# Hybrid convolution and latent-attention block on eight cores: the block finish on VectorE, a new order of scores, projections and value products, and later norm sums

## What was changed

The two passes of every block finish move from GpSimd to VectorE, behind the eviction of its row sums. In a step's scores the first tile is finished before the second begins, and the second tile starts with its rotary part. The units and early output products of a step stand ahead of its value products. In the opening, the norm sums move from the last pass to behind the first token group of the first convolution tile; VectorE's last additions, the split of the sum of squares and the inversions move behind the end of the opening, and the weights of the first two convolution tiles are scaled ahead of the inversions.

```diff
--- before.py
+++ after.py
@@ -253,8 +253,8 @@
         self.units = [(j, k0, k1) for k0, k1 in PASSES for j in range(2 * NF)]
         self.last_unit = {s: max(u for u in range(len(self.units)) if u % NU == s) for s in range(NU)}
         m = (2 * NF - self.J) * self.NG
-        self.nrm_bank = ((NP - 1) * m + (9 - self.J) * self.NG) % 8
-        self.conv_bank = (NP * m + self.NG + 1) % 8
+        self.conv_bank = NP * m % 8
+        self.nrm_bank = (NP * m + 1) % 8
 
 
         M0 = Z_P + max(8 * n * NF, 38 * KB + 16 * n)
...
@@ -668,22 +668,25 @@
                 for kc in range(k0, k1):
                     product(p, j, g, b_, kc)
                 C.nb += 1
-            if p == NP - 1 and j == 8:
-                hi, lo = C.sq0[0][:, 0, :], C.sq0[0][:, 1, :]
-                pe.wait_ge(*V.of("lo"))
-                for g in range(NG):
-                    b_ = C.nb % 8
-                    C.nb += 1
-                    a, b = C.GRP[g]
-                    take(b_, (A, ("rb", g)))
-                    pe_mm(pe, C.cut(b_, g), C.ones16[:, :], hi[:, a:b], True, False)
-                    pe_mm(pe, C.cut(b_, g), C.ones16[:, :], lo[:, a:b], False, True).then_inc(*T(("nrm", g)))
-                hb = C.nb % 8
-                C.nb += 1
-                take(hb, (A, ("rb", NG)))
-                for c in range(8):
-                    m = pe_mm(pe, C.psum[:, hb, 0:2], C.ones16[:, :], C.hsq[:, 2 * c:2 * c + 2], c == 0, c == 7)
-                m.then_inc(*T(("nrm", NG)))
+
+
+def pe_norms(C, pe, take):
+    T, V, A, NG = C.T, C.V, C.A, C.NG
+    hi, lo = C.sq0[0][:, 0, :], C.sq0[0][:, 1, :]
+    pe.wait_ge(*V.of("lo"))
+    for g in range(NG):
+        b_ = C.nb % 8
+        C.nb += 1
+        a, b = C.GRP[g]
+        take(b_, (A, ("rb", g)))
+        pe_mm(pe, C.cut(b_, g), C.ones16[:, :], hi[:, a:b], True, False)
+        pe_mm(pe, C.cut(b_, g), C.ones16[:, :], lo[:, a:b], False, True).then_inc(*T(("nrm", g)))
+    hb = C.nb % 8
+    C.nb += 1
+    take(hb, (A, ("rb", NG)))
+    for c in range(8):
+        m = pe_mm(pe, C.psum[:, hb, 0:2], C.ones16[:, :], C.hsq[:, 2 * c:2 * c + 2], c == 0, c == 7)
+    m.then_inc(*T(("nrm", NG)))
 
 
 def pe_project(C, pe, take, i, halo):
@@ -703,6 +706,8 @@
                 m.then_inc(*T(("pw", i, kc // 8), ("pj", i, g) if kc == 31 else None))
             elif kc == 31:
                 m.then_inc(*T(("pj", i, g)))
+        if i == 12 and g == 0:
+            pe_norms(C, pe, take)
 
 
 def pe_conv(C, pe, take):
...
@@ -859,19 +864,33 @@
     a, b = C.GRP[g]
     for h in range(2):
         pe.wait_ge(*V.of("q", p, g, h))
-    for i, (j, off, m1) in enumerate(ti):
+    r_ = C.QR[p % 2]
+
+    def plain(i):
+        j, off, m1 = ti[i]
         k_ = C.chunk(p, j // 4)
         k0 = j % 4 * 128
         for h in range(2):
-            take(2 * i + h, (A, ("exp", x, i)))
             pe.wait_ge(*A.of("k", p, j // 4, h))
-            pe_mm(pe, C.psum[:, 2 * i + h, off:b - a], k_[:, h, k0:k0 + 128], C.QN[p % 2][:, h, a + off:b], True, False)
+            m = pe_mm(pe, C.psum[:, 2 * i + h, off:b - a], k_[:, h, k0:k0 + 128], C.QN[p % 2][:, h, a + off:b], i == 0, i == 1)
+        return m
+
+    def rotary(i):
+        j, off, m1 = ti[i]
+        k_ = C.K2[:, j * 128:j * 128 + 128]
+        pe_half(C, pe, C.psum[:, 2 * i, off:b - a], k_, r_[:, a + off:b], 0, i == 1)
+        return pe_half(C, pe, C.psum[:, 2 * i + 1, off:b - a], k_, r_[:, a + off:b], 64, i == 1)
+
+    take(0, (A, ("exp", x, 0)))
+    take(1, (A, ("exp", x, 0)))
+    plain(0)
     pe.wait_ge(*P.of("r", p, g))
-    r_ = C.QR[p % 2]
-    for i, (j, off, m1) in enumerate(ti):
-        k_ = C.K2[:, j * 128:j * 128 + 128]
-        pe_half(C, pe, C.psum[:, 2 * i, off:b - a], k_, r_[:, a + off:b], 0, False)
-        pe_half(C, pe, C.psum[:, 2 * i + 1, off:b - a], k_, r_[:, a + off:b], 64, False).then_inc(*T(("qk", x, i)))
+    rotary(0).then_inc(*T(("qk", x, 0)))
+    if len(ti) > 1:
+        take(2, (A, ("exp", x, 1)))
+        take(3, (A, ("exp", x, 1)))
+        rotary(1)
+        plain(1).then_inc(*T(("qk", x, 1)))
 
 
 def pe_values(C, pe, take, x):
@@ -903,11 +922,11 @@
     for x in range(C.NS):
         if x + 1 < C.NS:
             pe_scores(C, pe, take, x + 1)
-        pe_values(C, pe, take, x)
         for u in C.units_at[x]:
             pe_unit(C, pe, take, u)
         for kg, d, g in C.early_at.get(x, ()):
             pe_a(C, pe, take, 0, kg, d, g)
+        pe_values(C, pe, take, x)
 
 
 def pe_a(C, pe, take, r, kg, d, g):
@@ -1047,15 +1066,14 @@
                 act.wait_ge(*C.hraw_in.of("all"))
                 act.e.activation(out=C.hsq[:, :], in_=C.hraw[:, :, :].rearrange("p k t -> p (k t)"),
                                  func=AF.Square, scale=1.0).then_inc(*A("hsq"))
-            if p == NP - 1 and j == 8:
-                act.wait_ge(*T.of("nrm", C.NG - 1))
-                for g in range(C.NG):
-                    c0, c1 = C.cols(g)
-                    act.e.activation(out=C.RB[:, c0:c1], in_=C.cut(C.nrm_bank + g & 7, g), func=AF.Sqrt,
-                                     scale=1.0 / D, bias=C.EPSA).then_inc(*A(("rb", g)))
-                act.wait_ge(*T.of("nrm", C.NG))
-                act.e.activation(out=C.RB[:, 30:32], in_=C.psum[:, C.nrm_bank + C.NG & 7, 0:2], func=AF.Sqrt,
-                                 scale=1.0 / D, bias=C.EPSA).then_inc(*A(("rb", C.NG)))
+    act.wait_ge(*T.of("nrm", C.NG - 1))
+    for g in range(C.NG):
+        c0, c1 = C.cols(g)
+        act.e.activation(out=C.RB[:, c0:c1], in_=C.cut(C.nrm_bank + g & 7, g), func=AF.Sqrt,
+                         scale=1.0 / D, bias=C.EPSA).then_inc(*A(("rb", g)))
+    act.wait_ge(*T.of("nrm", C.NG))
+    act.e.activation(out=C.RB[:, 30:32], in_=C.psum[:, C.nrm_bank + C.NG & 7, 0:2], func=AF.Sqrt,
+                     scale=1.0 / D, bias=C.EPSA).then_inc(*A(("rb", C.NG)))
 
 
 def act_conv(C, act):
...
@@ -1322,34 +1340,31 @@
             if p < NP - 1:
                 continue
             if j == 7:
-                squares("rest")
                 dve.wait_ge(*C.hraw_in.of("all"))
                 dve.e.tensor_copy(out=C.XG[:, :, 30:32], in_=C.hraw[:, :, :]).then_inc(*V("halo"))
-                dve.wait_ge(*A.of("hsq"))
-                for m in (32, 16):
-                    dve_tt(dve, C.hsq[:, 0:m], C.hsq[:, 0:m], C.hsq[:, m:2 * m], ALU.add).then_inc(*V("hsq"))
-                    dve.wait_ge(*V.now())
-                hi, lo = s0_[:, 0, :], s0_[:, 1, :]
-                dve.e.tensor_copy(out=hi, in_=C.acc[:, :]).then_inc(*V("hi"))
-                dve.wait_ge(*V.of("hi"))
-                dve_tt(dve, lo, C.acc[:, :], hi, ALU.subtract).then_inc(*V("lo"))
-            if j == 8:
-                banks += NG + 1
-            if j > 8:
-                q_ = C.n // 3
-                if j == 9:
-                    dve.wait_ge(*A.of("rb", NG))
-                invert(32 + q_ * (j - 9), 32 + q_ * (j - 8) if j < 11 else C.n2)
             if j == 9:
-                invert(30, 32)
                 dve.wait_ge(*C.const_in[0].of("all"))
                 dve.e.tensor_copy(out=C.id16[:, :], in_=C.idst[:, :]).then_inc(*V("id16"))
             if j == 10:
                 dve_weights(C, dve, 48)
                 dve_weights(C, dve, 49)
+    squares("rest")
     dve_weights(C, dve, 50)
     dve_weights(C, dve, 51)
+    hi, lo = s0_[:, 0, :], s0_[:, 1, :]
+    dve.wait_ge(*V.now())
+    dve.e.tensor_copy(out=hi, in_=C.acc[:, :]).then_inc(*V("hi"))
+    dve.wait_ge(*A.of("hsq"))
+    for m in (32, 16):
+        dve_tt(dve, C.hsq[:, 0:m], C.hsq[:, 0:m], C.hsq[:, m:2 * m], ALU.add).then_inc(*V("hsq"))
+        dve.wait_ge(*V.now())
+    dve_tt(dve, lo, C.acc[:, :], hi, ALU.subtract).then_inc(*V("lo"))
     dve_tile(C, dve, 13)
+    dve.wait_ge(*A.of("rb", NG))
+    q_ = C.n // 3
+    for k in range(3):
+        invert(32 + q_ * k, 32 + q_ * (k + 1) if k < 2 else C.n2)
+    invert(30, 32)
 
 
 def dve_conv(C, dve):
...
@@ -1529,6 +1544,8 @@
 def dve_evict(C, dve, u):
 
 
+    if u[0] == "s" and u[2]:
+        dve_finish(C, dve, u[1])
     if u[0] != "q":
         return
     T, V = C.T, C.V
@@ -1538,6 +1555,25 @@
     if p >= 2:
         dve.wait_ge(*T.of("qk", C.last_x(p - 2, g), len(C.step(C.last_x(p - 2, g))[2]) - 1))
     dve_tt(dve, C.QN[p % 2][:, h, a:b], C.cut(C.bank_of[u], g), C.RQB[:, a:b], ALU.mult).then_inc(*V(u))
+
+
+def dve_finish(C, dve, gb):
+
+
+    T, V, A = C.T, C.V, C.A
+    p, g = divmod(gb, C.NG)
+    a, b = C.GRP[g]
+    gate = C.G[:, 2 * p:2 * p + 2, a:b]
+    dve.wait_ge(*A.of("inv", gb))
+    dve_tt(dve, C.rl[:, :, 0:b - a], C.rl[:, :, 0:b - a], gate, ALU.mult).then_inc(*V(("rg", gb)))
+    dve.wait_ge(*V.of("rg", gb))
+    if gb == C.NGB - 1:
+        dve.wait_ge(*T.of("pv", C.NS - 1))
+        o = C.psum[:, 4:6, 0:b - a]
+    else:
+        dve.wait_ge(*A.of("oc", gb))
+        o = C.OC[gb % C.NOC][:, :, 0:b - a]
+    dve_tt(dve, gate, o, C.rl[:, :, 0:b - a], ALU.mult).then_inc(*V(("fin", gb)))
 
 
 def dve_sums(C, dve, x):
```

(34 more changed lines are left out.)

## What the kernel has to compute

```python
xn = rmsnorm(x, g_in)
proj = jnp.einsum('bsd,de->bse', xn, w_in)
gB, gC, h, z_conv, c_q, c_kv, k_rope, z_attn = jnp.split(proj, PROJ_SPLITS, axis=-1)
y_conv = gB * causal_short_conv(gC * h, conv_w)       # 3 taps
y_conv = y_conv * jax.nn.silu(z_conv)
q = rmsnorm(c_q, q_norm_g) @ w_uq                     # per head: 128 plain + 64 rotary
kv = rmsnorm(c_kv, kv_norm_g) @ w_ukv                 # per head: 128 key + 128 value
q_pe = apply_rope(q_pe, cos, sin)
k_pe = apply_rope(k_rope[:, :, None, :], cos, sin)    # shared by the heads
attn = chunk_causal_attention(q_full, k_full, v)      # chunks of 64, softmax
y_attn = attn * jax.nn.silu(z_attn)
y = jnp.concatenate([y_conv, y_attn], axis=-1)
out = rmsnorm(x + y @ w_out, g_final)
```

## Baseline

| | core 0 | core 1 | core 2 | core 3 | core 4 | core 5 | core 6 | core 7 |
|---|---|---|---|---|---|---|---|---|
| place | a | b | c | d | a | b | c | d |
| span, us | 2545.8 | 2535.7 | 2504.8 | 2509.5 | 2545.6 | 2544.8 | 2512.9 | 2524.4 |

### Profiler output for the unedited kernel

One profiled execution on the slowest core, in us unless ns is written; L12 is line 12 of the kernel. 1 busy time (PEld: TensorE's weight loads), 2 busy tenths in 40 slices (PEclk: granted clock), 3 DMA queues, 4 the chain that ended last, 5 costly groups with the idle time before them and its releaser, 6 DMA issues.

```text
span 2545.8 us, 37357 instructions; the slowest of 8 cores (2504.8 to 2545.8 us)
## 1 busy us (share of the span) xinstructions
PE 2423.6 (95%) x14187; PEld 1354.6 (53%) x14326; DVE 1194.0 (47%) x1499; ACT 545.8 (21%) x1053; POOL 335.7 (13%) x303
## 2 busy tenths in 40 slices
PE   6999999999999999999999999887888899999997
PEld 3555555555555555555555555444444566665443
DVE  4647656445544455443335333477677421115224
ACT  6872100000000000001001010455555300001013
POOL 1000000000000000000000000688788100000000
PEclk9999999999999999999999999999999999999999
DMA  8952444444444554430434444499996454448976
GB/s 176 244 149 83 138 124 145 145 152 144 151 142 146 156 156 144 131 109 24 131 108 126 133 131 105 70 127 135 135 124 141 142 154 143 143 143 251 321 245 207
DMA packets 127086, 373.76 MB, mean 147 GB/s; under 512 B 13616, under 2 KB 19376, under 8 KB 126640
## 3 DMA queue, kind: packets, MB, share of 16 engines
q1 hardware_dynamic: 106976, 311.81, 39.6%
q0 software_dynamic: 17616, 55.20, 15.6%
q10 hardware_dynamic: 2304, 4.20, 0.5%
HBM read 401.13 MB, written 58.79 MB: 181 GB/s over the span
## 4 chain that ended last, share of the span: by engine, by line
PE 85%; POOL 3%; DMA 3%; DVE 3%; issue 3%; ACT 3%; ACTq 0%; POOLq 0%; DVEq 0%; SPq 0%
PE ps L633 84%; POOL qt_a L1770 2%; DMA WQ_a<-w_uq_t 1%; DMA ust_a<-w_in_t 1%; PE ps L815 1%; POOL G_a L1793 1%; DVE HB_a L1250 0%; ACT HB_a L1231 0%; ACT rl_a L1148 0%; POOL rl_a L1790 0%; POOL qt_a L1766 0%; ACT uw_a L1021 0%; DVE RB_a L1299 0%; DVE RQB_a L1514 0%; DMA stg_a<-w_in_t 0%
## 5 line engine op out<-in xcount | busy, mean ns | idle before, releaser
L633 PE MATMUL ps<-XG,ws_a 128*128 128x360 bf16 (+2 forms) x7228 | 1271.6, 337 | 9.8 <-DVE ws_a L1250 5.4
L633 PEld LDWEIGHTS ps<-XG,ws_a 128*128 128x128 bf16 x7296 | 714.4, 98 | 562.1 <-issue 8.9
L1250 DVE TENSOR_TENSOR ws_a<-stg_a,g_in 128x1024 bf16<-128x1024 f32 x304 | 358.3, 1220 | 171.1 <-DMA stg_a<-w_in_t 171.1
L633 PE MATMUL ps<-XG,uw_a 128*128 128x360 bf16 (+1 forms) x1130 | 205.3, 341 | 25.4 <-DMA XG<-x_own 19.4
L1250 DVE TENSOR_TENSOR ACC_a<-ACC_a,PT_a 128x1024 f32<-128x1024 f32 (+7 forms) x128 | 180.8, 1412 | 18.3 <-ACT PT_a L1186 9.4
L633 PEld LDWEIGHTS ps<-XG,uw_a 128*128 128x128 bf16 x1152 | 113.5, 99 | 116.3 <-issue 31.0
L633 PE MATMUL ps<-YA_a,WO_a 128*128 128x360 bf16 x1024 | 159.3, 316 | 0.0
L633 PE MATMUL ps<-G_a,WO_a 128*128 128x360 bf16 x1024 | 158.8, 316 | 0.0
L1250 DVE TENSOR_TENSOR HA_a<-ps,XA_a 128x720 f32<-128x720 f32 x32 | 28.9, 904 | 217.0 <-PE ps L633 217.0
L633 PEld LDWEIGHTS ps<-G_a,WO_a 128*128 128x128 bf16 x1024 | 100.2, 98 | 56.0
L633 PEld LDWEIGHTS ps<-YA_a,WO_a 128*128 128x128 bf16 x1024 | 100.1, 98 | 56.1 <-issue 0.3
(11 more groups left out here) (153 smaller groups left out, 1818.6 us busy)
## 6 DMA issues: line engine op xcount, KB each, us to landing
stg_a<-w_in_t SPq DMA_DIRECT2D x304, 512.0 KB, 5.4
WO_a<-wbf SPq DMA_DIRECT2D x128, 512.0 KB, 4.5
wbf<-w_out_t POOLq DMA_DIRECT2D x64, 512.0 KB, 18.4
XA_a<-x_own SPq DMA_DIRECT2D x32, 360.0 KB, 4.5
outA<-HA_a SPq DMA_DIRECT2D x32, 360.0 KB, 13.1
ust<-w_in_t SPq DMA_DIRECT2D x21, 512.0 KB, 8.3
XG<-x_own POOLq DMA_DIRECT2D x15, 616.0 KB, 12.5
wst_a<-w_ckv SPq DMA_DIRECT2D x16, 576.0 KB, 5.4
```

What stands on the lines that cost most here:

```text
L633: return pe.e.matmul(o, l, r, start=start, stop=stop, skip_group_check=True)
L1250: return dve.e.tensor_tensor(out=o, in0=a, in1=b, op=op)
```

## A guess before measuring

The last of eight cores sets the time: core 0 loses about 38 us to near 2508, core 5 about 24 to 2521 and then sets the end; forecast 2522 us, range 2502 to 2550.

## On the chip

Faster: a run takes 0.62% less time than it did.

The changed kernel took 2534.4 us (median of 8 runs, 2532.53 to 2541.97). Its ratio to the kernel before is 0.9938, with a 95% interval of 0.9921 to 0.9955; of 2549.39 us that is about 16 us less, where the prediction had 27. Ratios and averages are taken over undisturbed runs, each ratio on one chip. The forecast direction was right, the time lies inside the stated range, and the gain was over a third short.

A forecast was written before the change was run, and what follows sets the result against it.

The forecast's parts named there:

- 38 was forecast for core 0: Core 0 in all: it would lose about 38 us and come near 2508.
- That the finish on VectorE would free most of TensorE's 30.3 us wait for the logarithm: Attention, core 0: the logarithm waits behind GpSimd's block finish; moving it to VectorE removes about 24 of 30.3 us.
- That projections ahead of the value products would hide the exponentials at no price: Attention, core 0: projections first and a first tile completed earlier give ScalarE time, removing about 9 of 17.7 us.
- The term that was not in the sum: Reload of the query weights on place a (cores 0 and 4): the prediction names no cost for it.
- That the opening would give 5 of 5.4 us: Hand-over to the convolution projections, core 0: inversions no longer precede weight scaling, removing about 5 of 5.4 us wait.
- That core 5 would fall by about 24 us: Core 5 (place b): 12 logarithm, 5 output copy, 5 weights and some mask waits, about 24 us, giving 2521.
- the 12 us meant to come from the logarithm wait: Core 5, attention: 12 of TensorE's 16.2 us wait for the logarithm would go.
- That VectorE's load on place b would rise from 81% to at most 91%: Core 5, attention: 24 finishes add 48 passes, 32 at 1.12 and 16 at 1.42 us, 59 us over some 560.
- The strongest way to the other side: Place b: VectorE's passes and in-order inverse waits delay exponentials, 1 us per 24 finishes plus 10 us, 2555; slower 0.10.

## Looking back

### Why the prediction was partly right and its size wrong

The main cause of the outcome: on place a, whose two cores (0 and 4) set the end, the time won ran into the reload of the query weights. The kernel went from 2549.39 to 2534.4 us, a ratio of 0.9938, and cores 0 and 4 gained 11.5 and 11.3 us where 38 was forecast for core 0. Attention itself gained them nothing in sum: from the first to the last query projection core 0 took 358.1 us instead of 362.4, core 4 363.4 instead of 358.2. With the reloads left out of the changed kernel, so that every head pair uses the first pair's weights, attention took 335.2 and 329.1 us, cores 0 and 4 fell from 2534.3 us to 2505.1 and 2498.4, and the kernel to 2523.62 us; with the reloads kept but the casting copies of the output weights moved out of attention, the two cores fell to 2504.9 and 2501.0. That 2523.62 lies near the 2522 that was forecast is luck: TensorE still waited 37.0 us for the logarithm on core 0, where the forecast left 6, and the end was then set by core 5. What the kernel before would gain without its reloads was not measured; its waits for them were 6.5 and 4.2 us, against 25.1 and 23.8 after.

**That the finish on VectorE would free most of TensorE's 30.3 us wait for the logarithm (24 us): wrong, and the first step that failed.** With the finish alone moved, the wait on core 0 fell to 23.0 us, by 7.3. The trace of before had shown that ScalarE's logarithm waited for GpSimd only 10.0 us in attention. The step read one link of the chain (TensorE waits for the logarithm) and took the next link (the logarithm waits for the finish) for the whole reason. What the rest is was not isolated; in ScalarE's program the logarithm stands behind two exponentials. In the whole change the wait lost 1.1 us (30.3 to 29.2), and that is a difference of two larger ones: with value products first in the changed kernel it was 16.5 us, so the finish and the new order of scores took 13.8 off, and projections first put 12.7 back.

**That projections ahead of the value products would hide the exponentials at no price (9 of 17.7 us): too low as a gain, and the price was missed.** 13.8 us of that wait went (17.7 to 3.9). But value products had been covering ScalarE while it came to the logarithm, and covering the reload. With value products put first again in the changed kernel, the waits for the logarithm, the exponentials and the reload on core 0 were 16.5, 16.1 and 15.0 us; with projections first 29.2, 3.9 and 25.1. Both orders gave the same kernel time (ratios 0.9930 and 0.9938).

**The term that was not in the sum, put at nothing without a reason: the reload.** The single buffer of query weights can be loaded only after the last plain projection of a head pair, and the first of the next pair comes 12.1 us later, in the head pair looked at, where it had come 15.6 us later before. The load took 19.0 us. The waits rose from 6.5 to 25.1 us on core 0, and behind four of the five waits the granted clock was 0.50 to 0.53 (the level of 1.2 GHz), which made 16 matmuls last 4.7 to 5.0 us instead of 2.60. Together that is about 34 us, against 9 us before (one tail). The 6.5 us stood in the profile before; it was the sign that a quicker pace of TensorE could be charged there.

**Why the load is long.** It shares its way with copies that cast the output weights in DRAM: with them moved to the convolution the same load landed in 5.6 us, not 15.0 (medians on core 0). The share of time that the DMA engines were busy from 1700 to 1900 us was 1.00 to 1.02 with the copies and 0.16 to 0.22 without. Whether the copies delay the load inside GpSimd's own queue or by filling the engines was not separated. The Trainium skill, page "DMA: Bandwidth & Descriptors", section "Anatomy of one DMA — SWDGE (gpsimd) path", has a fit of 2.0 us plus the bytes over 436 GB/s; for the 1 MiB that the load reads that is an estimate of 4.4 us, and the measured 5.6 us among light traffic is not far from it.

**That the opening would give 5 of 5.4 us: right for the wait, not clear of noise for the time.** The wait for scaled weights on core 0 fell from 5.4 to 1.0 us, and the new opening alone made the kernel 0.9975 of before, with an interval (0.9950 to 1.0000) that reaches no change. The finish alone gave 0.9974 (0.9961 to 0.9987). The two multiplied make 0.9949, against 0.9938 for the whole change; the 0.1% between them, for the new orders of scores, projections and values, is smaller than the intervals.

**That core 5 would fall by about 24 us: near it in the profiled pair (21.7) by luck, and wrong in its make-up.** The kernel before stood high on that core when it was profiled, at 2544.8 us; over ten runs beside the experiments it averaged 2535.9 there, and on that chip the changed kernel without its reloads, for which TensorE does not wait on that core anyway, averaged 2521.8: 14 us less. Of the 12 us meant to come from the logarithm wait nothing came; it rose from 16.2 to 24.8 us. The output copy's 8.8 us went, as did 7.1 of 8.3 us behind masks. Attention on core 5 was 8.9 us shorter and began 9.2 us earlier. Most of it came with the new order of scores, by exclusion: the finish alone made it 2.6 us shorter, the opening alone 0.1, and the changed kernel with value products first 8.5. In that kernel the waits for the logarithm (13.7 us), the output copy (7.6), the masks (6.2) and the exponentials (3.1) sum to 30.6 us against 38.3 before, nearly all of the 8.5. Of the 9.2 us some is the varying arrival of x, since with the opening alone attention began only 3.4 us earlier on that core.

**That VectorE's load on place b would rise from 81% to at most 91% (59 us): the bound held, the price was wrong by most of it.** From 1600 to 2000 us VectorE was busy 323.9 us before and 330.0 after, 81% and 83%, on core 5. Forty of the passes took 39.5 us there, 0.99 us each where 1.22 was priced. The larger miss is that the additions beside them became cheaper once GpSimd no longer made these passes: from 1500 to 1990 us 281 additions of all shapes took 329.2 us before and 289 took 300.0 after. On core 0 it was 153.4 us for 107 before and 117.5 for 110 after (1600 to 1950 us). The Trainium skill, page "SBUF — State Buffer", section "Who interferes with whom", says that a VectorE instruction with two inputs in SBUF contends with a GpSimd instruction that reads SBUF. These additions are such instructions, and in the sums the trace agrees, with 1434 ns for an average addition on core 0 before and 1068 after; some shapes became slower.

**The strongest way to the other side, VectorE's in-order wait for the inverse: the wait came, the harm did not.** VectorE waited 36.5 us for the inverse on core 0. With the reloads out, cores 0 and 4 fell by 29 and 36 us with that wait still there (42.2 us), so it was not the floor. ScalarE's exponentials did wait 51.7 us for VectorE's additions, 9.7 before, but not for this reason: with the finish alone moved VectorE waited 45.0 us for the inverse and the exponentials 3.2 us for the additions, and with value products first in the changed kernel 3.6 us. It is the order with projections first that raised it. On core 5, on whose place it was feared, the exponentials waited 4.7 us for the additions before, 5.8 with the finish alone moved and 25.4 with the whole change, and attention there still became 8.9 us shorter.

### What to carry to other kernels

Follow a wait back until its releaser's own wait is priced: the largest wait of the engine that bounds may owe only a third to the engine that the change relieves (10.0 of 30.3 us here). List the single-buffered reloads of a loop and compare the time from "last use" to "next use" with their landing time; a small wait there (6.5 us here) can be the next floor, and speed won elsewhere is charged to it, here with a lower clock behind four of five waits. When work moves between VectorE and GpSimd, price what it takes away from the other engine's contention as well as what it adds. Judge a core by several runs before its gain is called a forecast come true: core 5's 21.7 us in one pair of profiles was about 14 by averages.

### What the runs showed of the hardware

- Taking two passes per block off GpSimd made the VectorE additions beside it cheaper, from 1434 to 1068 ns on average (core 0, 1600 to 1950 us), but not evenly: 720 elements went from 1895 to 909 ns, 1024 from 1720 to 1358, and 464 rose from 1516 to 1817. VectorE's busy time on core 0 from 1600 to 1900 us fell, from 197.7 to 194.7 us, although it did the finish as well.
- A casting load of query weights that writes 512 KB landed in 5.6 us (median) among light traffic and in 15.0 us with 512 KB casting copies in flight (core 0).
- On core 0, idle stretches of TensorE of 3.5 to 7.2 us were followed by a granted clock of 0.50 to 0.53 for the next 4.7 to 5.0 us. Behind shorter waits the 16 matmuls took 2.60 us in one place (a wait of 2.57 us) and 3.87 in another (2.56 us).
- Moving 64 casting copies into the convolution cost place d most, which uses each weight tile for the fewest tokens: TensorE's waits for scaled weights were 118.4 us on core 3 (848 tokens), 62.8 on core 2 (944), 13.0 on core 1 (1072) and none on core 0 (1232), where in the changed kernel the most was 7.0. Core 7 went from 2477.2 to 2633.1 us.
